# Part of a mixture of experts computed whole on TensorE, its gathers skipping those rows by a bound

## The chip, the cores and the metric

One core of one Trainium2 chip runs the whole kernel as one program. The metric is the device time of that program in microseconds (us). The time before is 2508.6 us, the median of 3 runs (2503.6 to 2512.05).

## What is computed

512 tokens of 1024 channels pass through two transformer blocks. The change is in the last layer of the second block. In this layer every token scores 128 keys twice for each of 8 heads, keeps the best 16 sums of two keys, and each pair of keys names one of 128 * 128 = 16384 experts. An expert is one row of 1024 numbers in `peer_u` and one in `peer_v`. Cut to what matters:

```
e1 = take_along_axis(i1, top_c // 16)        # first key, 0..127
e2 = take_along_axis(i2, top_c % 16)         # second key, 0..127
expert = e1 * 128 + e2                       # 8 heads x 16 per token
gate = softmax(top_s)
a = einsum("bcd,bchkd->bchk", h, peer_u[expert])
w = gate * gelu(a)
y = einsum("bchk,bchkd->bcd", w, peer_v[expert])
x = x + gate2 * y
```

All arrays are 32-bit floats. So a token reads 128 rows of `peer_u` and 128 rows of `peer_v`, each of 4 KB.

## The kernel before

The tokens are worked in two halves of two tiles of 128 tokens. `dense(hf)` is everything up to the key scores of a half; the expert layer of the first half runs beside `dense(1)`, and that of the second half runs after it, with nothing else left to do. This last stretch is what the change rewrites.

**One row of a list for 128 tokens.** Tokens stand on the 128 partitions. Gather number n (0 to 511 for each table, 256 to 511 in the second half) brings, for one head and one place of the list, the row that each of the 128 tokens of a tile wants: 128 rows of 4 KB, 512 KB. It is one indirect DMA of GpSimd (`gather`, L569 to L571; the profile's POOL). The text calls the 256 steps of the second half slots: slot s is gather and dot 256 + s.

**The u side.** `gather_u(n)` (L573) brings `peer_u` rows into a ring of buffers. `dot(n)` on VectorE (DVE, L1862 to L1872) multiplies them with the token's h2 and sums, one number per token. Every 32 dots, ScalarE (ACT) applies gelu, and `weigh` (L1874) multiplies by the gates.

**The v side.** `gather_v(n)` (L589) brings rows of `peer_v`, in an order of rows in which 4 gathers make a batch. `combine(b)` on TensorE (PE, L886 to L904) multiplies a batch by a small weight matrix and adds it into the PSUM banks `y_bank`. A v gather is issued `V_LAG` = 40 slots behind the u gather of the same number. The last 24 v gathers of the first half (six batches) are held back and issued in slots 8 to 31 of the second half, so that 280 v gathers and 256 u gathers lie in the last stretch.

**Buffers.** The rings hold 8 buffers for u and 8 for v while the dense part runs. In the last stretch they grow by `U_MORE` = 6 and `V_MORE` = 8 (the weights' ring and a dead activation region), so 14 and 16. `gather_u` waits for the dot that used its buffer, `gather_v` for the combine that used its own. All gathers are issued in one order on one engine (L601 to L611): four u, then four v, and a gather that waits holds up all behind it.

**Routing.** `route(r)` on DVE (L1801 to L1834) makes the list of one head of one tile: 16 routes in a half. Two run ahead of slot 0; in the kernel before, the rest run one in 16 slots. `gather_lists` and `turned_idx` (L1845, L1855) turn a pair of heads' lists into the v side's order by two small TensorE products (`turn_idx`, L868); `turned_idx` of the first pair of the second half stands behind dot 24.

**The order on each engine is written out ahead.** Pieces of expert work carry planned times, and `Between` (L231) lets an engine's stream take them up to a given time. Each engine executes its stream strictly in order, with semaphore waits between engines.

**Weights.** SP loads the dense layers' weights in chunks of 512 KB into `ring` (5 buffers); a chunk is 8 fp32 matmuls of 128x128 by 256 columns, or 4 of 512 columns (`mmw`, L636). The profile records each fp32 matmul twice, so a chunk is 16 records, and a combine of 8 matmuls too.

Of the kernel before, what the change touches and what calls it, by code (L numbers as in the profile page):

```python
# [49 lines left out]
FROM_PSUM = 32  # L50
# [7 lines left out]
U_MORE, V_MORE = 6, 8  # L58
U_WIDE, V_WIDE = HALF_ROWS + 2 * U_BUFS, HALF_ROWS


def slot_of(n, bufs, more, wide):

    m = n - wide
    if m < 0:
        return n % bufs, n // bufs
    k = m % (bufs + more)
    return k, m // (bufs + more) + (wide // bufs if k < bufs else 0)


def before_in_slot(n, bufs, more, wide):

    m = n - wide
    if m >= bufs + more:
        return n - bufs - more
    return n - bufs if m < bufs else None


def u_slot(n):
    return slot_of(n, U_BUFS, U_MORE, U_WIDE)  # L80


def v_slot(n):
    return slot_of(n, V_BUFS, V_MORE, V_WIDE)
# [18 lines left out]
for _name, _n in (("sinks", 8), ("b_f", 8), ("mla_q_g", QK - 64), ("mla_k_g", QK - 64)):  # L103
# [6 lines left out]
       "place": slice(1104, 1112), "group": slice(1112, 1128)}  # L110
N_CST = 1128
# [70 lines left out]

STAGES = ("norm0", "sgu", "qkv", "band", "sp", "branch0", "branch1", "branch2", "out", "norm1", "q_mem", "mem", "o_mem",
# [21 lines left out]
class Pace:  # L205
# [11 lines left out]
    def dot(self, n):  # L217
        if n >= HALF_ROWS:
            return math.inf
        first = self.mark[0, "pq"] + 12.0  # L220
        return first + self.HEAD * min(n, V_LAG) + self.BOTH * max(n - V_LAG, 0)

    def batch(self, b):
        i = N_CG * b + N_CG - 1
        if i >= HALF_ROWS - V_HELD:
            return math.inf
        last = HALF_ROWS - 1 - V_LAG
        return self.dot(V_LAG + min(i, last)) + max(i - last, 0) * self.TAIL + self.BEHIND
# [57 lines left out]
def build(nc, T, out):  # L286
    plan = attention_plan()
    pace = Pace()
    with ExitStack() as ctx:
# [23 lines left out]
        sq_next = region(F0 + 2048, KB, W)  # L313
# [42 lines left out]
        x_tok = region(F0, TH, D)  # L356
        rows_b = region(F0 + 2048, 3, D)
        sub_keys = region(F0 + 5120, 2 * HEADS, N_KEYS)
        qpT = region(F0 + 7168, KB, W)
        o2_tok = region(S0, TH, D)  # L360
        h2T = region(Z0, KB, W)

# [7 lines left out]
        u_buf = [u_rows[:, i, :] for i in range(U_BUFS)] + [ring[:, i, :] for i in range(RING)] + [region(Z0, D)]  # L370
        v_buf = [v_rows[:, i, :] for i in range(V_BUFS)] + [region(F0 + 2048 + i * D, D) for i in range(7)] + [region(Z0 + D, D)]
# [3 lines left out]
        score_of = [score_a[:, 0:2048], score_a[:, 2048:], region(X0, 2048), region(S0, 2048)]  # L375
        gates_raw = score_a[:, 0:GATES_EARLY * W].rearrange("p (a b) -> p a b", a=GATES_EARLY)
        sq_early = score_a[:, 2048:2048 + TH * HEADS * 64]
        x_back = score_a[:, 2048:].rearrange("p (a b) -> p a b", a=TH)
# [16 lines left out]
        nibble = cst[:, CST["nibble"]].bitcast(U32)  # L395
        at = [0]
# [33 lines left out]

        def row_of(hf, s):
            return mod[:, 2 + s, :] if hf == 0 else rows_b[:, s, :]
# [12 lines left out]
        turn_bank, y_bank = psum[4], psum[6:8]  # L445
# [4 lines left out]
        def o_bank(x):  # L450
# [11 lines left out]
                 "u_used gl_ready w_ready idx_turned idxT_ready w_turned wide_ready v_used y_freed y_ready stored "  # L462
                 "act_own dve_own").split()
# [3 lines left out]
        u_landed = [sem(f"u_landed{i}") for i in range(U_BUFS + U_MORE)]  # L467
        v_landed = [sem(f"v_landed{i}") for i in range(V_BUFS + V_MORE)]
# [5 lines left out]
        def _(sp):  # L474
# [13 lines left out]
            for hf in range(HALVES):  # L488
# [30 lines left out]
                if hf == 0:  # L519
                    sp.wait_ge(S["mla_saved"], 32)  # L520
                    sp.wait_ge(S["kv_saved"], 32)
                else:
                    sp.wait_ge(S["rows_saved"], 16)
                    sp.dma_start(region(F0 + 2048, 3 * D), rows_d.to_broadcast([P, 3 * D])).then_inc(S["rows_back"], 16)
# [9 lines left out]
            sp.wait_ge(S["routed"], TH * HEADS)  # L534
            sp.wait_ge(S["x2_saved"], 16)
            sp.dma_start(x_back, x2_d).then_inc(S["x2_back"], 16)
            for t in range(NT):
                sp.wait_ge(S["y_ready"], t + 1)
                sp.dma_start(out[t * P:(t + 1) * P, :], x_back[:, t, :] if t < TH else x_tok[:, t - TH, :]).then_inc(S["stored"], 16)
# [4 lines left out]
        def _(gp):  # L544
# [24 lines left out]
            def gather(rows_buf, table, slot, where, landed):  # L569
                gp.indirect_dma_start(rows_buf[slot], None, table,  # L570
                                      bass.IndirectOffsetOnAxis(ap=where, axis=0)).then_inc(landed[slot], 16)  # L571

            def gather_u(n):  # L573
# [7 lines left out]
                if n >= U_BUFS:  # L581
                    before = before_in_slot(n, U_BUFS, U_MORE, U_WIDE)
                    if before is not None:
                        gp.wait_ge(S["u_used"], before + 1)
                    else:
                        gp.wait_ge(S["lin_evacuated"], LIN[1]["end"])
                gather(u_buf, T["peer_u"], u_slot(n)[0], idx[:, t % 2, j:j + 1], u_landed)

            def gather_v(n):  # L589
# [4 lines left out]
                if n >= V_BUFS:  # L594
                    before = before_in_slot(n, V_BUFS, V_MORE, V_WIDE)
                    if before is not None:
                        gp.wait_ge(S["v_used"], before // N_CG + 1)
                    else:
                        gp.wait_ge(S["lin_evacuated"], LIN[1]["end"])
                gather(v_buf, T["peer_v"], v_slot(n)[0], idx_v[:, k % 4, col:col + 1], v_landed)  # L600
# [14 lines left out]
        def _(pe):  # L615
# [270 lines left out]
            def combine(b):  # L886
# [8 lines left out]
                if q == 0 and t >= 1:  # L895
                    pe.wait_ge(S["y_freed"], t)
                for half in range(2):
                    for s in range(N_CG):
                        lo = h % PH * WIDE + i * P + s * CG
                        slot, _ = v_slot(N_CG * b + s)  # L900
                        last = mm(y_bank[half][s * CG:(s + 1) * CG, :], w_wide[:, lo:lo + CG],  # L901
                                  v_buf[slot][:, half * 512:(half + 1) * 512],
                                  start=q == 0, stop=q == CG - 1, skip_group_check=True)
                last.then_inc(S["v_used"], 1)  # L904

            def experts():

                for k in range(NT * PAIRS):
# [6 lines left out]
                    for q in range(PER_PAIR):  # L915
                        ends_half = (k + 1) % (TH * PAIRS) == 0
                        if q == (4 if ends_half else 1) and k + 1 < NT * PAIRS:
                            yield math.inf if ends_half else pace.batch(b + q) + EARLY - 1.0
                            turn_idx(k + 1)
                        if q == PER_PAIR - 1 and k + 1 < NT * PAIRS:  # L920
                            yield pace.batch(b + q)
                            turn_w(k + 1)
                        yield pace.batch(b + q) + (FIRST if (b + q) % CG == 0 else 0.0)
                        combine(b + q)

# [303 lines left out]
            for hf in range(HALVES):  # L1229
                dense(hf)  # L1230
            experts_now[0].rest()
# [3 lines left out]
        def _(ac):  # L1235
# [118 lines left out]
            def gate_exp(k):  # L1354

                ac.wait_ge(S["gate_arg"], k + 1)
                g = gate_w[:, k % 2, :]
# [22 lines left out]
            def experts():  # L1380

                for k in range(NT * PAIRS):
                    b = PER_PAIR * k
                    yield pace.dot(PAIR * k + 20)
                    gate_exp(k)
                    yield pace.dot(PAIR * k + PAIR - 1) + 12.0
                    gelu(k)
                    yield pace.batch(b - 1) + 6.0 if b % (TH * CG) else pace.batch(b) - 6.0
# [3 lines left out]
            experts_now = Between(experts())  # L1392

# [4 lines left out]
            def dense(hf):  # L1398
# [10 lines left out]
                if hf == 0:  # L1409
                    ac.wait_ge(S["mem_in"], 16)  # L1410
                    square_pairs(memT)
                    ac.wait_ge(S["rstd_ready"], 1)
                for t in range(TH):
# [3 lines left out]
                else:  # L1417
                    ac.wait_ge(S["x2_saved"], 16)
# [206 lines left out]
                until(hf, "o2")  # L1625
                for t in range(TH):
# [4 lines left out]
                if hf == 0:  # L1631
                    ac.wait_ge(S["kv_saved"], 32)
# [16 lines left out]
                def key_scores(h):  # L1649
                    for t in range(TH):  # L1650
                        evac(score_of[TH * hf + t][:, 2 * h * P:2 * (h + 1) * P], width=2 * P)
# [13 lines left out]
            for t in range(TH):  # L1665
                for half in range(2):
                    ac.activation(psum[2 * t + half][:, :], h2_b[:, t, half * 512:(half + 1) * 512], ACT.Copy).then_inc(S["h2_copied"], 1)
# [654 lines left out]
```

## Time and profile before

| what | us |
|---|---|
| median of the runs, without the profiler | 2508.6 |
| lowest and highest run | 2503.6, 2512.05 |
| span of the profiled execution (the only time shown of it) | 2607.5 |
| TensorE busy over the span | 2023.8 |
| VectorE busy over the span | 1327.2 |
| GpSimd busy over the span | 1076.8 |

The span is the profiled execution's time from first to last instruction. It is 3.9% above the median of the runs, which are made without the profiler. Lines of the trace name the line of the kernel, the engine, the operation and the tiles (output <- inputs); "busy" is the time in which an instruction ran, and the words behind an arrow name what ended the wait before it. DMA share is the mean busy share of the core's 16 DMA engines. PEclk is TensorE's granted clock as a share of its full speed.

### The profile page before, as it was taken

To read this page: it belongs to the slowest core of one execution; us is meant where nothing else is said; L and a number is where in the kernel's file an instruction comes from. 1 tells how busy PE (TensorE), PEld (TensorE's weight loads), DVE (VectorE), ACT (ScalarE), POOL (GpSimd) and SP (SyncE) were. 2 spreads that over 40 slices of the span, in tenths; PEclk is the share of its full clock that TensorE was granted. 3 is DMA by queue.
4 is the path that set the end of the run, shared out by engine and by line. 5 is a ranking of instruction groups with operands and counts; after the bars stand their busy time and mean duration, and the time that the engine had idled before them with its cause. 6 is when DMAs were issued, how large, how long until landed. Compare 5 with 4: busy or idle time off the path is not lost.

```text
span 2607.5 us, 26629 instructions
## 1 busy us (share of the span) xinstructions
PE 2023.8 (78%) x9392; PEld 1389.1 (53%) x9392; DVE 1327.2 (51%) x2969; ACT 503.5 (19%) x1204; POOL 1076.8 (41%) x1090
## 2 busy tenths in 40 slices
PE   8999999999889879998999999798723344423435
PEld 6888788886568757775777764455500000000001
DVE  5554110013238965557645359553776566575660
ACT  3312232012532221133110123322200000000000
POOL 2110000000004545545555445554576666667665
PEclk9999999989889979999999889789856556556667
DMA  7586334434239969998999989878999999999998
GB/s 281 180 325 210 106 129 153 154 121 139 83 140 347 391 228 380 387 393 313 392 386 405 374 299 345 310 283 337 351 359 388 381 372 357 381 355 387 350 377 320
DMA packets 214998, 780.08 MB, mean 299 GB/s; under 512 B 23923, under 2 KB 26547, under 8 KB 213843
## 3 DMA queue, kind: packets, MB, share of 16 engines
q0 software_dynamic: 155120, 564.84, 56.8%
q1 hardware_dynamic: 57560, 208.49, 22.2%
q10 hardware_dynamic: 2187, 5.05, 0.6%
q8 instruction: 76, 1.25, 0.2%
q14 instruction: 55, 0.45, 0.0%
HBM read 771.70 MB, written 6.58 MB: 298 GB/s over the span
## 4 chain that ended last, share of the span: by engine, by line
PE 62%; issue 13%; DVE 12%; another core or an unknown queue 4%; POOL 4%; DMA 3%; ACT 2%; ACTq 0%; SPq 0%; POOLq 0%; DVEq 0%
PE bank L637 47%; PE bank L901 5%; POOL main L570 3%; PE bank L835 2%; PE bank L853 2%; DVE main L1871 2%; DMA main<-in_peer_v,idx_v 1%; DVE dots L1871 1%; PE bank L844 1%; DVE ring L1871 1%; ACT main L1248 1%; PE bank L719 1%; DMA ring<-in_w_stream 1%; DVE best_v L1817 1%
## 5 line engine op out<-in xcount | busy, mean ns | idle before, releaser
L637 PE MATMUL bank<-main,ring 128*128 128x256 f32 x4864 | 1083.7, 383 | 16.8 <-ACT main L1248 4.3
L637 PEld LDWEIGHTS bank<-main,ring 128*128 128x128 f32 x4864 | 924.8, 192 | 176.9 <-issue 44.4
L570 POOL DMA_INDIRECT main<-in_peer_v,idx_v x512 | 518.6, 1013 | 438.0 <-PE bank L901 244.5
L901 PE MATMUL bank<-main,w_wide 128*32 128x512 f32 x2048 | 397.0, 797 | 308.0 <-issue 152.3
L570 POOL DMA_INDIRECT main<-in_peer_u,idx x427 | 440.4, 1031 | 343.1 <-DVE dots L1871 169.0
L901 PEld LDWEIGHTS bank<-main,w_wide 128*32 128x32 f32 x2048 | 81.3, 133 | 565.7 <-issue 564.3
L1871 DVE CUSTOM_DVE_ANT_0 main<-h_a,main 128x1024 f32<-128x1024 f32 x256 | 313.7, 1225 | 101.2 <-DMA main<-in_peer_u,idx 87.6
L1248 ACT ACTIVATE main<-bank 128x256 f32<-128x256 f32 (+3 forms) x304 | 124.3, 421 | 716.4 <-PE bank L637 582.1
L637 PE MATMUL bank<-ring,main 128*128 128x512 f32 (+3 forms) x624 | 239.6, 537 | 9.7 <-DMA ring<-in_w_stream 7.4
L1871 DVE CUSTOM_DVE_ANT_0 main<-bank,main 128x1024 f32<-128x1024 f32 x144 | 176.3, 1224 | 59.2 <-remote 26.4
L637 PEld LDWEIGHTS bank<-ring,main 128*128 128x128 f32 x624 | 109.5, 196 | 112.9 <-issue 96.1
L565 POOL DMA_DIRECT2D main<-in_norm_g x1 | 0.5, 527 | 351.9 <-ACT small L1268 351.9
L1871 DVE CUSTOM_DVE_ANT_0 ring<-bank,ring 128x1024 f32<-128x1024 f32 x80 | 97.9, 1224 | 44.3 <-remote 19.5
L853 PE MATMUL bank<-main 128*128 128x64 f32 (+1 forms) x496 | 86.5, 311 | 29.6 <-ACT main L1341 10.3
L1710 DVE TENSOR_TENSOR main<-main 128x256 f32<-128x256 f32 x36 | 15.3, 426 | 183.5 <-ACT main L1458 169.6
L835 PE MATMUL bank<-main 128*128 128x256 f32 (+9 forms) x224 | 89.4, 487 | 24.3 <-issue 10.0
L563 POOL DMA_DIRECT2D main<-in_w_ada x48 | 25.3, 529 | 190.6 <-DVE main L1746 190.6
L853 PEld LDWEIGHTS bank<-main 128*128 128x128 f32 x496 | 77.7, 227 | 40.1 <-ACT main L1341 23.8
L570 POOL DMA_INDIRECT ring<-in_peer_u,idx x85 | 80.5, 947 | 34.9 <-issue 23.6
L1363 ACT ACTIVATE dots<-dots 128x32 f32<-128x32 f32 x16 | 3.7, 229 | 437.7 <-DVE dots L1871 221.3
L1327 ACT ACTIVATE main<-bank,small 128x256 f32<-128x256 f32 (+3 forms) x112 | 57.1, 510 | 147.3 <-DVE small L1772 70.2
L1772 DVE CUSTOM_DVE_ANT_0 bank<-bank,cst 128x128 f32<-128x128 f32 (+3 forms) x64 | 32.0, 500 | 89.8 <-PE bank L835 87.7
(253 smaller groups left out, 1534.1 us busy)
## 6 DMA issues: line engine op xcount, KB each, us to landing
ring<-in_w_stream SPq DMA_DIRECT2D x372, 512.0 KB
main<-in_w_ada POOLq DMA_DIRECT2D x48, 512.0 KB, 9.1
main<-in_peer_v,idx_v POOLq DMA_INDIRECT x512
main<-in_peer_u,idx POOLq DMA_INDIRECT x427
main<-in_sub_keys SPq DMA_DIRECT2D x2, 1024.0 KB
main<-rows_d SPq DMA_DIRECT2D x1, 1536.0 KB
ring<-in_peer_u,idx POOLq DMA_INDIRECT x85
main<-in_xT ACTq DMA_DIRECT2D x1, 1024.0 KB, 5.4
```

The lines of the kernel that those rows point to most:

```text
L570: gp.indirect_dma_start(rows_buf[slot], None, table, bass.IndirectOffsetOnAxis(ap=where, axis=0)).then_inc(landed[slot], 16)
L637: ins = pe.matmul(o, lhsT, rhs, **kw)
L719: last = mm(b[:, t:t + 1], sq[:, first + k, t * P:(t + 1) * P], ones[:, 0:1], start=k == 0 and t == 0, stop=k == nb - 1, skip_group_check= ...
L835: mm(s_bank[u % 2][:, 0:nk], q_of(x), k_of(x, b0 * P, nk), start=True, stop=True).then_inc(S["s_ready"], 1)
L844: last = pe.transpose(pt_bank[x["r"] % 2][:, j * P:(j + 1) * P], probs[:, u % 3, j * P:(j + 1) * P], ident)
L853: last = mm(o_bank(x)[:, x["h"] * dv:(x["h"] + 1) * dv], probsT[:, u % 2, j * P:(j + 1) * P], v_of(x, kb_), start=j == 0, stop=j == len(x[ ...
L901: last = mm(y_bank[half][s * CG:(s + 1) * CG, :], w_wide[:, lo:lo + CG], v_buf[slot][:, half * 512:(half + 1) * 512], start=q == 0, stop=q ...
L1248: ac.activation(dst, s, func, **kw).then_inc(S["lin_evacuated"], 1)
L1327: ac.activation(probs[:, u % 3, 0:nk], s_bank[u % 2][:, 0:nk], ACT.Exp, scale=neg_r[:, x["tl"]:x["tl"] + 1] if kind == "mem" else -1.0, bi ...
L1772: st(ve.tensor_tensor_reduce(out=s[:, 0:nk], in0=s[:, 0:nk], in1=causal, scale=1.0, scalar=3.0e38, op0=ALU.add, op1=ALU.min, accum_out=low ...
L1817: st(ve.max(best[:, 0:8], cand[:, :]))
L1871: st(ve.tensor_tensor_reduce(out=u_buf[slot], in0=h2, in1=u_buf[slot], scale=1.0, scalar=0.0, op0=ALU.mult, op1=ALU.add, accum_out=dots[:, ...
```

## The change

The second half treats experts whose first key is 88 or more (the upper 40 of 128 key blocks, 5120 experts) in another way, and the others as before.

- **Gathers skip.** Gathers of the second half carry a bound: an index above 11263 brings nothing. The number of gathers stays the same, and each dot still covers all 128 partitions; the weight of a skipped row is set to zero (in `weigh`).
- **Hidden blocks.** For each of the 40 key blocks SP loads 512 KB of `peer_u` (laid out on the host as weight chunks), and TensorE multiplies it with all 256 tokens of the half: 8 matmuls of 256 columns. ACT applies gelu into `hidden`.
- **Gates as a matrix.** For each token a small product of two one-hot matrices (first key times gate, 128x40; second key, 128x128) gives that token's gates for the 40 blocks. The 256 tokens go in 32 groups of 8 (`place_gates`). Per group DVE makes the first-key matrix in two operations of 320 elements (`one_of_e1`), ACT the second-key one in 9 operations (`one_of_e2`), and DVE multiplies the gates into `hidden` (`weigh_hidden`, 320 elements).
- **Output blocks.** For each of the 40 blocks SP loads 512 KB of `peer_v`, and TensorE adds hidden times block to both tiles' outputs: 4 matmuls of 512 columns, into the PSUM banks that the combines use.
- **Routing is denser.** The 14 routes left run one in 7.75 slots, over slots 1 to 110.
- **Order.** Hidden blocks are put in slots 1 to 79 (one in 2 slots), gate groups in slots 84 to 146 (one in 1.8), output blocks in slots 144 to 218 (one in 1.9).
- **Buffers.** Both gather rings stay at 8; the added buffers go. The held v gathers stay, without a bound.
- Smaller: tile 0's and 1's results are added to x2 read back one tile at a time; a dot reads h2 from PSUM from a tile's 17th row on (before: from the half's 33rd); some regions move, with waits for `x2_saved`, `kv_saved` and `routed` placed earlier on ACT.

```diff
+E_BLOCKS = 40
+E_FIRST = N_KEYS - E_BLOCKS
+GATHERED = E_FIRST * N_KEYS
+TG = 8
+A_FROM, A_STEP = 1.0, 2.0
+G_FROM, G_STEP = 84.0, 1.8
+Y_FROM, Y_STEP = 144.0, 1.9
...
+            def expert_blocks(of):
+                for j in range(E_BLOCKS):
+                    n = done[0]
+                    sp.wait_ge(S["w_used"], n - RING + 1)
+                    sp.dma_start(ring[:, n % RING, :], of(j)).then_inc(w_landed[n % RING], 16)
+                    done[0] += 1
...
-            def gather(rows_buf, table, slot, where, landed):
+            def gather(rows_buf, table, slot, where, landed, n):
+                kept = dict(bounds_check=GATHERED - 1, oob_is_err=False) if n >= HALF_ROWS else {}
                 gp.indirect_dma_start(rows_buf[slot], None, table,
-                                      bass.IndirectOffsetOnAxis(ap=where, axis=0)).then_inc(landed[slot], 16)
+                                      bass.IndirectOffsetOnAxis(ap=where, axis=0), **kept).then_inc(landed[slot], 16)
...
+            def hidden_block(j):
+                w = take()
+                if j == 0:
+                    pe.wait_ge(S["lin_evacuated"], LIN[1]["end"])
+                if j >= 2:
+                    pe.wait_ge(S["a_done"], j - 1)
+                for k in range(KB):
+                    last = mmw(e_bank[j % 2][:, 0:W], w[:, k * P:(k + 1) * P], h2T[:, k, :], start=k == 0, stop=k == KB - 1)
...
+            def place_gates(g):
+                pe.wait_ge(S["one_e2_ready"], g + 1)
+                pe.wait_ge(S["one_e1_ready"], g + 1)
...
+                for i in range(TG):
+                    last = mm(e_bank[g % 2][:, i * E_BLOCKS:(i + 1) * E_BLOCKS], one_e2[:, g % 2, i, :], one_e1[:, g % 2, i, :],
+                              start=True, stop=True)
...
+            def output_block(j):
+                w = take()
...
+                for t in range(TH):
+                    for half in range(2):
+                        last = mmw(y_of(TH + t)[half][:, :], hidden[:, j, t * P:(t + 1) * P], w[:, half * 512:(half + 1) * 512],
+                                   start=j == 0 and t == TH - 1, stop=False, skip_group_check=True)
...
+            for d in range(HALF_ROWS):
+                experts_now[0].until(LAST + d)
+                blocks_now.until(LAST + d)
...
+                for r in range(2, TH * HEADS):
+                    at_ = routed_at(r - 1) if r > 2 else 1.0
+                    for p, _ in enumerate(route(first + r)):
+                        yield LAST + at_ + PIECE * p
...
+                    st(ve.scalar_tensor_tensor(gates, e_all[:, k // PAIRS - TH, 0, c:c + PAIR], float(E_FIRST), gate_of(k), ALU.is_lt, ALU.mult))
```

## Rows read from the trace of the kernel before

**Rows 1.** Busy time by stage: stretch, its length, engines' busy time, clock, DMA share, GB/s.
```profile
core 0: us, PE busy (x) PEld busy (x) DVE busy (x) ACT busy (x) POOL busy (x), PEclk, DMA share, GB/s
1813.00:1868.00 55.00, 51.47 (x266) 42.37 (x266) 37.44 (x94) 8.46 (x24) 30.41 (x28) 0.97 0.94 363
1950.00:2450.00 500.00, 194.23 (x755) 43.72 (x756) 317.13 (x708) 17.89 (x30) 335.02 (x355) 0.60 0.97 374
2539.00:2607.00 68.00, 36.22 (x178) 7.47 (x178) 3.10 (x5) 0.55 (x2) 35.38 (x38) 0.73 0.86 326
```
**Rows 2.** GpSimd in order of time: neighbouring gathers, and the last one.
```profile
2484.95 0.94 POOL L570 DMA_INDIRECT main<-in_peer_v,idx_v  x1 [0.30 <-issue]
2486.20 0.93 POOL L570 DMA_INDIRECT main<-in_peer_v,idx_v  x1 [0.31 <-issue]
...
2593.24 0.93 POOL L570 DMA_INDIRECT main<-in_peer_v,idx_v  x1 [0.30 <-issue]
```
**Rows 3.** The chain that ended last: a gather's issue to landing, at the end.
```profile
2593.24 6.33 DMA main<-in_peer_v,idx_v
```
**Rows 4.** One 50 us stretch of busy time by stage (columns of rows 1).
```profile
1950.00:2000.00 50.00, 18.85 (x90) 4.15 (x91) 28.86 (x62) 0.00 (x0) 37.80 (x41) 0.64 1.03 410
```
**Rows 5.** VectorE in order of time: first and last piece of a route, then dots.
```profile
1801.71 0.29 DVE L1795 MAX8 small<-main 128x8 f32<-128x128 f32 x1 [6.64 <-ACT main L1248]
...
1810.78 0.18 DVE L1834 SCALAR_TENSOR_TENSOR idx<-small 128x16 uint32<-128x16 f32 x1
...
2112.94 1.22 DVE L1871 CUSTOM_DVE_ANT_0 ring<-bank,ring 128x1024 f32<-128x1024 f32 x1
2114.09 0.08 DVE L1871 DVE_READ_ACCUMULATOR2_ANT dots<- 128x1 f32 x1
2114.21 1.22 DVE L1871 CUSTOM_DVE_ANT_0 main<-bank,main 128x1024 f32<-128x1024 f32 x1
```
**Rows 6.** Groups of VectorE's instructions: operations of 256 and 512 elements.
```profile
L1815 DVE TENSOR_TENSOR cand<-small 128x256 f32<-128x256 f32 x12 | 5.1, 429 | 8.7 <-issue 5.0 <-DVE dots L1871 2.0 <-remote 1.6
L1832 DVE TENSOR_TENSOR onehot<-onehot,top_i 128x512 f32<-128x512 f32 x13 | 9.0, 692 | 3.1 <-issue 2.0 <-DVE onehot L1830 0.7
```
**Rows 7.** The chain that ended last in the dense part: a combine, then five weight chunks.
```profile
1314.51 1.85 PE bank L901 x16
1316.36 17.46 PE bank L637 x80
```
**Rows 8.** TensorE in order of time where the last stretch begins.
```profile
1868.60 3.64 PE L901 MATMUL bank<-main,w_wide 128*32 128x512 f32 x32
1872.17 0.62 PE L874 MATMUL bank<-cst,placed_e 128*128 128x16 f32 x4
1881.02 3.64 PE L901 MATMUL bank<-main,w_wide 128*32 128x512 f32 x16 [8.23 <-DMA main<-in_peer_v,idx_v]
```
**Rows 9.** Groups of instructions: matmuls of 40 columns; ACT of 1024 elements (L1640).
```profile
L637 PE MATMUL bank<-ring,main 128*128 128x40 f32 x64 | 7.5, 283 | 0.0
L1640 ACT ACTIVATE main<-main 128x1024 f32<-128x1024 f32 x4 | 4.2, 1057 | 14.9 <-DVE main L2209 14.9
L1375 ACT ACTIVATE w_wide<-bank 128x128 f32<-128x128 f32 x14 | 3.9, 277 | 201.1 <-remote 92.2 <-issue 78.1 <-PE bank L883 24.6
```
**Rows 10.** Busy time in stretches of the dense part (columns of rows 1).
```profile
650.00:1100.00 450.00, 403.65 (x1938) 307.83 (x1937) 259.74 (x653) 125.68 (x330) 159.56 (x149) 0.93 0.74 276
1150.00:1200.00 50.00, 37.15 (x179) 27.36 (x180) 39.43 (x94) 17.86 (x46) 24.61 (x23) 0.85 0.84 306
1700.00:1800.00 100.00, 86.59 (x387) 49.00 (x385) 46.21 (x84) 24.82 (x52) 48.04 (x45) 0.85 0.84 312
1850.00:1900.00 50.00, 26.55 (x141) 15.82 (x140) 32.98 (x77) 9.33 (x19) 34.81 (x33) 0.78 0.96 373
```
**Rows 11.** VectorE: `turned_idx` behind dot 24 of the second half.
```profile
1895.69 0.19 DVE L1860 CAST idx_v<-bank 128x32 uint32<-128x32 f32 x1 [0.32 <-DVE best_i L1818]
```
**Rows 12.** GpSimd: plain load (L563); gathers (L570) shortest, median and longest, ns.
```profile
L563 POOL DMA_DIRECT2D main<-in_w_ada x48 | 25.3, 529 | 190.6 <-DVE main L1746 190.6
...
L570 POOL DMA_INDIRECT main<-in_peer_v,idx_v x212: 932/937/1871, 1905.3 to 2511.0; - x106
```

More of the change, by code:

```diff
@@ L581, in gather_u @@
                 if n >= U_BUFS:
[L582 to L587, printed above, removed]
+                    gp.wait_ge(S["u_used"], n - U_BUFS + 1)
+                gather(u_buf, T["peer_u"], u_slot(n)[0], idx[:, t % 2, j:j + 1], u_landed, n)
             def gather_v(n):
@@ L594, in gather_v @@
                 if n >= V_BUFS:
[L595 to L600, printed above, removed]
+                    gp.wait_ge(S["v_used"], (n - V_BUFS) // N_CG + 1)
+                gather(v_buf, T["peer_v"], v_slot(n)[0], idx_v[:, k % 4, col:col + 1], v_landed, n)
             for hf in range(HALVES):
@@ new lines, in experts @@
+                yield pace.dot(0) - 12.0
+                for r in range(2):
+                    for _ in route(r):
+                        yield pace.dot(0)
+                gather_lists(0)
+                gate_args(0)
+                routing = None
+                for n in range(HALF_ROWS):
+                    k, j = n // PAIR, n % PAIR
+                    yield pace.dot(n)
+                    dot(n)
+                    if j == 4 and k:
+                        weigh(k - 1)
+                    if j % TOPK == 6 and n // TOPK + 2 < TH * HEADS:
+                        routing = route(n // TOPK + 2)
+                    if j % TOPK >= 6 and routing is not None:
+                        yield pace.dot(n) + 1.3
+                        next(routing, None)
+                    if j == 24:
+                        turned_idx(k)
+                    if j == PAIR - 2 and k + 1 < TH * PAIRS:
+                        for _ in routing:
+                            pass
+                        gather_lists(k + 1)
+                        gate_args(k + 1)
+                    if n == ROWS_PER_TILE + V_LAG + 4:
+                        finish(0)
@@ new lines, in weigh_hidden, with expert_blocks @@
+            def weigh_hidden(g):
+                at_ = g * TG
+                ve.wait_ge(S["g_ready"], g + 1)
+                if g == 0:
+                    ve.wait_ge(S["a_done"], E_BLOCKS)
+                part = hidden[:, :, at_:at_ + TG]
+                st(ve.tensor_tensor(part, part, e_bank[g % 2][:, 0:TG * E_BLOCKS].rearrange("p (i e) -> p e i", i=TG), ALU.mult), S["w_made"])
+            def expert_blocks():
+                for g in range(TH * GROUPS + 2):
+                    if g < TH * GROUPS:
+                        yield place_at(g) - 2.0
+                        one_of_e1(g)
+                    if g >= 2:
+                        yield place_at(g - 2) + 2.0
+                        weigh_hidden(g - 2)
```

350 lines of the change are left out of this document (242 added, 108 removed).

## The prediction

> **What bounds the kernel now.** I read the busy time by stage first, to find the stretch that the change touches. Up to about 1868 us the dense part runs; then TensorE is at 0.60 of its clock and busy for 194 of 500 us, while the DMA engines are at 0.97 [rows 1]. So the last stretch is bound by transfers, not by an engine that computes. From 1813 us to the last issue at 2593 us it brings 536 gathers of 512 KB.
>
> Next the GpSimd timeline, for how much else is near: gathers follow each other every 1.245 us, 0.94 busy and 0.30 of issue [rows 2]. Two gathers per slot are 2.49 us of GpSimd. The transfer of one takes 0.524 MB / 374 GB/s = 1.40 us at the mean rate and 1.28 us at the best stretch's 410 GB/s [rows 1, 4]; two are 2.56 to 2.80 us. So GpSimd stands only 3 to 11% behind the DMA engines, and this decides most of what follows.
>
> Then the VectorE timeline: a dot every 1.27 us, a route 9.25 us from first to last piece [rows 5]. One route in 16 slots makes 1.27 + 0.58 + 0.1 (gates and lists, some eight operations of at most 0.43 us in 32 slots, an estimate from [rows 6]) = 1.95 us per slot: free now. TensorE's combine is 1.85 us at full clock and 3.64 at half [rows 7, 8], once in 4 slots: free too.
>
> **The change, part by part.**
>
> *Bytes.* Counted on the reference's inputs, 30.5% of the second half's rows have a first key of 88 or more (23 to 55 of the 128 in a gather). 512 gathers lose 156 gathers' worth; 80 blocks come in. Net 76 transfers of 512 KB, at 1.28 to 1.40 us: 97 to 106 us less DMA time. I take 1.34, the middle of two rows of the same stretch.
>
> *GpSimd.* The number of gathers does not fall. What a bound does to the issue time no row shows. It is the same instruction as in [rows 12], so I take 0.94 us again; the ends are the plain load's 0.53 us (a gather without any index work) and the longest gather's 1.87. So 2.49 us per slot remains and becomes the floor wherever DMA falls below it.
>
> *Price of a hidden or output block:* 17.46 / 5 = 3.49 us at full clock [rows 7]. 80 blocks are 279 us of TensorE, beside a stretch in which it was mostly idle. *Gate groups:* 64 records of 40 columns took 7.5 us, so 16 records take 1.9 us; 32 groups, 60 us [rows 9]. ACT needs 8 x 0.28 + 1.06 = 3.3 us per group of 1.8 slots (4.5 us) [rows 9]: hidden by the gathers. *VectorE:* 320 elements lie between 0.43 and 0.69 us [rows 6]; by their slope 0.49, three per group with gaps 1.58 us, 0.88 per slot of the gate stage.
>
> The sum, slot by slot, each stage at its dearest engine:
>
> 1. **Start.** TensorE frees itself at 1868.6 us [rows 8]; VectorE is by then near slot 16. In the kernel before it combines two held batches at once and turns the lists at 1872. Now the plan puts five hidden blocks ahead of the first held combine and nine ahead of the list turn at slot 19: 9 x 3.49 + 2 combines (3.7 to 5.6) = 35 to 37, so the turn comes at about 1905. Behind the waiting `turned_idx` stand all later dots; behind the gather waiting for the held combine, 18 us late, stand the u gathers. Slot 24 comes at 1908, 12 us later than before [rows 11].
> 2. **Slots 24 to 84.** VectorE 1.27 + 9.25/7.75 + 0.1 = 2.57; GpSimd 2.49; DMA (2 x 0.695 + 0.5) x 1.34 = 2.53; TensorE 3.49/2 + 1.85/4 + 0.03 = 2.24. 60 x 2.57 = 154: 2062.
> 3. **84 to 110.** Routes and gate groups meet: VectorE 2.57 + 0.88 = 3.45. 26 x 3.45 = 90: 2152.
> 4. **110 to 144.** GpSimd 2.49 (VectorE 2.25). 34 x 2.49 = 85: 2237.
> 5. **144 to 220.** DMA (1.39 + 0.526) x 1.34 = 2.57; GpSimd 2.49; TensorE 3.49/1.9 + 0.46 + 0.03 = 2.33. 76 x 2.57 = 195: 2432.
> 6. **To the end.** 27 slots of two gathers (the u gathers run 8 ahead), then 40 v gathers: 94 x 1.245 = 117: 2549. From the last issue to the end of the span 14 us, as now [rows 2]: 2563.
> 7. **Fewer buffers.** With 8 v buffers a batch may be issued only when the one two before it is combined: 6.3 us of landing [rows 3], 2 of combine, against 5 us of issue for the batch between: up to 3 us for each of the last ten batches, less as the transfers are smaller. I take 8 of 0 to 30: 2571. In the steady stages 8 buffers are 20 us of lead against about 13 (four v issues, landing, dot), so no stall of their own; for several engines within 5% of each other in stages 2 to 5 I add 2% of 524, 10 us: 2581.
>
> Moved waits on ACT, the read-back in two parts and the earlier PSUM copies cost nothing: their transfers land tens of us earlier or lie beside stage 1.
>
> So the span goes from 2607.5 to 2581, by -26.5 us. The runs without the profiler stand at 2508.6 / 2607.5 = 0.962 of it; -25.5 us gives **2483**.
>
> *A rule weighed against the trace.* TensorE has two clock levels, 1.2 and 2.4 GHz. The granted mean was 0.93 of the upper one at 90% busy, 0.85 at 74 and 87%, 0.78 at 53%, 0.60 at 39% [rows 1, 10]; stages 2 and 5 want TensorE for 87 and 91% at full clock, so at 0.92 it stays just below the bound. The Trainium skill (TensorE: Matmul & The Clock Gate, Part 1: The HAM clock gate) says that the lower level is the default and that recent activity releases the upper one. If activity kept it released throughout, the sum would be the same 2483 and rival A would fall away; the rows at 74 to 87% busy do not show that.
>
> **The rivals.**
>
> *A. TensorE becomes the bound, as its clock stays lower: slower.* For: rows at 74 to 87% busy show 0.85, and every wait for a block or a combine lowers it. Against: a TensorE that is late is busier, and at 90% it had 0.93. At 0.78 stage 2 takes 2.87 and stage 5 2.99 us per slot: 18 + 32 = 50 us, span 2631, **2531**. It decides from 0.83 down, where it eats the 26.5 us; at 0.85 the result is about 2500.
>
> *B. The bound makes a gather dearer on GpSimd: slower.* With x us more, the sum grows by 434x - 11 (stages 2, 4, 5, 6). Break-even at x = 0.08; at 0.2 it is 76 us, **2556**. For: the row's own spread reaches 1.87. Against: the same instruction.
>
> *C. A gather gets cheaper.* Skipped rows save 0.305 of the 0.41 us by which a gather exceeds a plain load [rows 12], 0.125. Stages 4 and 6 gain 20 us; 2 and 5 are held by others: **2464**.
>
> *D. The bound does not free transfer time* (skipped rows still occupy the engines). DMA is then 3.35 and 3.38 us per slot in stages 2 and 5: +47 + 62, +15 elsewhere: **2602**. Against it only the words of the change; no row shows it.
>
> *E. The transfer rate does not reach the best stretch's:* at the 363 GB/s at which gathers and weights ran side by side [rows 1] a gather takes 1.44 us; stages 2 and 5 gain 10 + 15 us, **2507**, no change. Against it the 410 GB/s of [rows 4]. The Trainium skill (DMA: Bandwidth & Descriptors, Where 436 GB/s comes from) puts a core's limit to HBM at about 358 GB/s; by that a gather takes 1.46 us, an estimate, and the result is 2511, but the row of 410 lies above that limit.
>
> **How the numbers follow.** 0.3%, 7.5 us, is what a measurement here can tell from no change. Forecast 0.43 (0.39 faster, 0.04 same: larger losses of coupling); its own range is 2455 to 2510. A 0.24 (0.05 same, at a clock of 0.85). B 0.15 (0.03 same). C 0.09. D 0.07. E 0.02, same. Faster 0.48, same 0.14, slower 0.38. The range leaves out D, the tails of A and B above 2560 and what lies below C with all losses gone: 2440 to 2560.
>
> **What would show it.** Right: DMA share in the last stretch falls from 0.97 to about 0.9 or below; L570's lines keep 1.245 us from issue to issue, with GpSimd unbroken in stages 4 and 6; `turned_idx` of the first pair comes near 1908; the densest VectorE lies around 2060 to 2150. Wrong: gathers of another length (B, C); bytes of the gather queue not lower by 30% (D); a clock below 0.83 with TensorE over 95% busy (A).

## The result, and the profile after

The changed kernel takes 2572.81 us (median of 4 runs, 2568.9 to 2581.42), the kernel before 2510.32 beside it (4 runs, 2503.6 to 2514.5): a ratio of 1.0258, 95% interval 1.0222 to 1.0293. It is slower, by 62.5 us, where 2483 and a gain were forecast.

The profiled execution after has a span of 2579.6 us; its own time is 2581.42, span plus 1.8. The forecast's sum by stages ended at 2581 us of span. So the sum came out (in part by luck, as shown below), and the step behind it, from a span to a time of the runs, did not: the profiled execution shown ahead of the prediction (span 2607.5) was itself some 97 us slower than that kernel's usual ones, as the first experiment shows.

Busy time by stage, the stretches of the sum (columns as in [rows 1]):

```profile
1813.00:1868.00 55.00, 54.44 (x281) 45.27 (x280) 36.00 (x91) 13.60 (x29) 28.38 (x27) 1.00 0.87 329
1868.00:1950.00 82.00, 71.04 (x349) 51.40 (x348) 74.04 (x194) 10.26 (x22) 53.68 (x55) 0.92 0.98 373
1950.00:2062.00 112.00, 94.62 (x479) 66.26 (x477) 102.50 (x264) 31.08 (x71) 82.45 (x83) 0.86 0.98 367
2062.00:2152.00 90.00, 65.82 (x357) 44.79 (x361) 84.83 (x190) 56.74 (x141) 56.39 (x56) 0.63 0.74 230
2152.00:2237.00 85.00, 78.13 (x386) 51.08 (x379) 61.18 (x111) 50.13 (x125) 66.41 (x62) 0.63 0.83 261
2237.00:2432.00 195.00, 174.51 (x618) 66.86 (x616) 97.10 (x164) 1.79 (x7) 148.99 (x152) 0.95 1.00 372
2432.00:2580.00 148.00, 59.58 (x296) 12.92 (x296) 41.52 (x69) 1.34 (x5) 92.98 (x94) 0.70 0.77 248
```

Each stage but the last has a nearly full engine, and not always the same one: VectorE (third busy column) is busy for 84.83 of 90 us where routes and gate groups meet; from 2237 to 2432 GpSimd issues gathers without a break, one in 1.295 us (the 152 of the row count those cut by the stretch's ends). TensorE's clock, of 2.4 GHz, is 0.86 and more in the stages that multiply blocks, and 0.63 in the two stages of the gate groups; in the second of these it is busy for 78.13 of 85 us.

GpSimd in order of time, in that late stage, against [rows 2]:

```profile
2242.71 0.99 POOL L611 DMA_INDIRECT main<-in_peer_u,idx  x1 [0.30 <-issue]
2244.01 0.99 POOL L611 DMA_INDIRECT main<-in_peer_u,idx  x1 [0.30 <-issue]
```

A gather with a bound takes 0.99 us and not 0.94: 1.295 from issue to issue. The gather queue's row (packets, MB, share of the 16 engines), first from the page of the kernel before, traced anew below, then from the page of after, shows that the bound does free bytes; the row of the gates' matmuls shows that these take longer than costed:

```profile
q0 software_dynamic: 155120, 564.84, 57.8%
...
q0 software_dynamic: 155120, 483.03, 50.8%
...
L992 PE MATMUL bank<-score_a,main 128*128 128x40 f32 x512 | 94.5, 364 | 34.5 <-DVE main L2168 21.1
```

### The profile page after: what moved, and what is told of

Read it like the earlier page. It is cut to its first block and busy times, and to the rows that moved or that the text cites. A ratio compares the mean times of both kernels' runs of the same rounds, so it can differ in the third digit from the quotient of the medians.

```text
span 2579.6 us, 30780 instructions
## 1 busy us (share of the span) xinstructions
PE 2303.9 (89%) x10870; PEld 1639.8 (64%) x10870; DVE 1375.6 (53%) x3073; ACT 632.9 (25%) x1536; POOL 1104.1 (43%) x1090
## 3 DMA queue, kind: packets, MB, share of 16 engines
q0 software_dynamic: 155120, 483.03, 50.8%
## 5 line engine op out<-in xcount | busy, mean ns | idle before, releaser
L670 PE MATMUL bank<-main,ring 128*128 128x256 f32 x5504 | 1224.7, 383 | 11.2 <-ACT main L1620 5.0
L670 PEld LDWEIGHTS bank<-main,ring 128*128 128x128 f32 x5504 | 1044.3, 191 | 201.9 <-issue 51.2
L611 POOL DMA_INDIRECT main<-in_peer_u,idx x512 | 540.7, 1056 | 386.3 <-DVE dots L2036 195.8
L934 PE MATMUL bank<-main,w_wide 128*32 128x512 f32 x2048 | 311.1, 734 | 142.4 <-DMA main<-in_peer_v,idx_v 136.2
L670 PE MATMUL bank<-ring,main 128*128 128x512 f32 (+3 forms) x944 | 383.5, 559 | 8.1 <-DVE main L2218 7.3
L2036 DVE CUSTOM_DVE_ANT_0 main<-bank,main 128x1024 f32<-128x1024 f32 x224 | 274.2, 1224 | 146.5 <-issue 128.7
L670 PEld LDWEIGHTS bank<-ring,main 128*128 128x128 f32 x944 | 168.8, 194 | 196.6 <-issue 181.4
L934 PEld LDWEIGHTS bank<-main,w_wide 128*32 128x32 f32 x2048 | 64.1, 124 | 303.5 <-issue 301.6
L992 PEld LDWEIGHTS bank<-score_a,main 128*128 128x128 f32 x512 | 91.2, 277 | 57.4 <-issue 42.1
L992 PE MATMUL bank<-score_a,main 128*128 128x40 f32 x512 | 94.5, 364 | 34.5 <-DVE main L2168 21.1
L886 PEld LDWEIGHTS bank<-main 128*128 128x128 f32 x496 | 78.6, 229 | 31.4 <-ACT main L1443 24.8
L1525 ACT ACTIVATE main<-cst,score_a 128x128 f32<-128x128 f32 x256 | 78.1, 388 | 42.9 <-PE bank L992 42.9
```

The source lines that it names most:

```text
L611: gp.indirect_dma_start(rows_buf[slot], None, table, bass.IndirectOffsetOnAxis(ap=where, axis=0), **kept).then_inc(landed[slot], 16)
L670: ins = pe.matmul(o, lhsT, rhs, **kw)
L886: last = mm(o_bank(x)[:, x["h"] * dv:(x["h"] + 1) * dv], probsT[:, u % 2, j * P:(j + 1) * P], v_of(x, kb_), start=j == 0, stop=j == len(x[ ...
L934: last = mm(y_of(t)[half][s * CG:(s + 1) * CG, :], w_wide[:, lo:lo + CG], v_buf[slot][:, half * 512:(half + 1) * 512], start=q == 0 and t ...
L992: last = mm(e_bank[g % 2][:, i * E_BLOCKS:(i + 1) * E_BLOCKS], one_e2[:, g % 2, i, :], one_e1[:, g % 2, i, :], start=True, stop=True)
L1525: last = ac.activation(one_e2[:, g % 2, i, :], keys, ACT.Abs, bias=turned[t][:, 2 * P + at_ + i:2 * P + at_ + i + 1])
```

## The experiments

**The kernel before, traced once more.** No edit.

> The kernel before, unchanged, traced once more. Theory 1: the traced execution that the prediction worked from was a slow one, and in the usual ones the last stretch is paced by GpSimd's issue (536 gathers at 1.245 us are 667 us, and 1813 + 667 + 14 = 2494). Then this trace has a span within 0.5% of the time of its own run, near 2510 us, gathers in the last stretch follow each other every 1.25 to 1.30 us nearly without a break, and their transfers move over 400 GB/s. Theory 2: tracing slows this kernel by 4% and the other hardly. Then the span is again near 2600 us beside a time near 2510.

2512.51 us, span 2510.7. Busy time by stage of the new trace, the stretch that stands in [rows 1]:

```profile
1950.00:2450.00 500.00, 180.53 (x804) 38.34 (x804) 337.09 (x738) 21.47 (x36) 368.55 (x390) 0.61 1.03 409
```

390 gathers in 500 us against 355, at 409 GB/s against 374: 1.282 us each. GpSimd's 1.245 stands 3% behind, not "3 to 11%". That is some 56 of the 97 us. The other 40 lie ahead of slot 24: TensorE is free for the held combines 42 us earlier, at 1826.88 us and not at 1868.60 [rows 8], as its timeline shows:

```profile
1825.00 1.95 PE L1216 MATMUL bank<-main 128*128 128x128 f32 x16
1826.88 3.64 PE L901 MATMUL bank<-main,w_wide 128*32 128x512 f32 x32
1830.45 0.62 PE L874 MATMUL bank<-cst,placed_e 128*128 128x16 f32 x4
```

Why that one execution was slow stays open. With this trace the loss can be laid out along the slots. VectorE's `turned_idx` stands behind dots 24, 56, 88 and so on; its starts in us (in brackets: since the one before). The first row is the end of TensorE's last matmul of the dense part (L1216 above, L1313 in the changed kernel):

| slot | before, new trace | after | lost since the row above |
|---|---|---|---|
| end of the dense part | 1827.0 | 1833.4 | 6.4 |
| 24 | 1855.3 (28.3) | 1883.1 (49.7) | 21.4 |
| 56 | 1934.4 (79.1) | 1968.6 (85.5) | 6.4 |
| 88 | 2018.2 (83.8) | 2058.5 (89.9) | 6.1 |
| 120 | 2101.0 (82.8) | 2153.5 (95.0) | 12.2 |
| 152 | 2183.9 (82.9) | 2240.7 (87.2) | 4.3 |
| 184 | 2268.9 (85.0) | 2323.4 (82.8) | -2.2 |
| 216 | 2351.8 (82.9) | 2407.8 (84.3) | 1.5 |
| 248 | 2433.2 (81.4) | 2487.2 (79.4) | -2.0 |
| end of span | 2510.7 (77.5) | 2579.6 (92.4) | 14.9 |

These are 68.9 us between the spans. The first 6.4 say nothing of the change: leaving out the trace ahead of the prediction, the dense part ends between 1815.7 and 1833.4 us in all traces of this case, at 1827.3 us in the mean for the kernel before and at 1827.3 for the changed one (runs below included), and the trace of after has the latest end. The medians of the runs are 62.5 us apart. Three places make up the rest: the start 21, slots 24 to 152 29, the end 15; slots 152 to 248 give back 3.

**Fewer buffers alone**, in the kernel before.

```diff
-U_MORE, V_MORE = 6, 8
+U_MORE, V_MORE = 0, 0
```

> The kernel before with both gather rings left at 8 buffers in the last stretch (the change's size). Theory 1 (GpSimd's issue is the bound, and 8 slots of lead cover the landing): 2510 to 2530 us, ratio 1.000 to 1.008. Rival (the depth of the rings was what kept the transfers flowing, and the change's loss is the depth): 2550 us or more, ratio 1.016 or over.

2528.32 us, ratio 1.007 (1.0036 to 1.0105). Its marks lie within 5 us of the new trace's up to slot 248 (2436.5); from there to the end of the span (2533.5) it takes 97.0 us instead of 77.5. Fewer buffers cost at the end and nowhere else.

**The bound alone**, in the kernel before; rows above the bound are left out of the result.

```diff
...
-                                      bass.IndirectOffsetOnAxis(ap=where, axis=0)).then_inc(landed[slot], 16)
+                                      bass.IndirectOffsetOnAxis(ap=where, axis=0), **kept).then_inc(landed[slot], 16)
...
```

(`kept` is `bounds_check=88 * N_KEYS - 1, oob_is_err=False` from gather 256 on, nothing before.)

> The kernel before with the change's bound on the second half's gathers and nothing else of the change; the rows above the bound are left out of the result. Theory 1: fewer bytes buy nothing, and the gather that carries a bound takes 0.05 us longer (0.99 against 0.94 in the trace of after), 512 x 0.05 = 26 us: 2525 to 2540 us, ratio 1.006 to 1.012. Rival (transfers are the bound, as the trace of before said): 30% fewer bytes bring the stretch down to GpSimd's floor, 2490 us or less, ratio under 0.993.

2511.06 us, ratio 0.9995 (0.997 to 1.002): neither time came. The same stretch as above:

```profile
1950.00:2450.00 500.00, 179.84 (x804) 39.09 (x804) 337.16 (x738) 21.47 (x36) 382.99 (x385) 0.60 0.85 280
```

Bytes fall by 32% (409 to 280 GB/s) and nothing is gained: GpSimd's 1.299 us per gather takes over where the transfers' 1.282 stood.

**The changed kernel without the bound.**

```diff
-                kept = dict(bounds_check=GATHERED - 1, oob_is_err=False) if n >= HALF_ROWS else {}
+                kept = {}
```

> The changed kernel with the bound taken away: the gathers bring all 128 rows, the weights of the upper rows are still zero, so the result is the same. If transfers hold the changed kernel's stages with block loads (2.5 transfers per slot at 1.28 us = 3.2 us against 2.57): +36 and +48 us, less 26 us for the cheaper gather, about 2630 us, ratio to before 1.045 to 1.055. If only GpSimd, VectorE and TensorE hold it: 2540 to 2550 us, ratio 1.012 to 1.016.

2656.57 us, ratio 1.0594 (1.0551 to 1.0638). Busy time by stage, two stages with block loads:

```profile
1950.00:2062.00 112.00, 81.95 (x393) 52.87 (x393) 77.07 (x201) 13.67 (x31) 61.54 (x65) 0.86 1.03 409
2237.00:2432.00 195.00, 158.09 (x529) 59.48 (x522) 80.10 (x137) 1.57 (x6) 117.42 (x125) 0.90 1.03 408
```

Here the transfers hold the block stages, at the same 409 GB/s. So the bound is worth 84 us inside the changed kernel. That makes room for the blocks' loads; against the kernel before nothing of it is left.

**Gates normalised later.** VectorE's timeline of the changed kernel shows a wait at slot 7 that the kernel before does not have:

```profile
1819.37 0.17 DVE L1996 SCALAR_TENSOR_TENSOR idx<-cst 128x16 uint32<-128x16 f32 x1
1836.58 0.18 DVE L2043 TENSOR_REDUCE small<-cst 128x2 f32<-128x32 f32 x1 [17.04 <-ACT cst L1460]
```

It waits for ScalarE's exponential, which stands behind the dense part's last copies. The edit puts that normalisation behind the next route.

```diff
-                    if r % PH == 0:
-                        norm_gates(TH * PAIRS + r // PH - 1, S["gates_done"])
+                    if r == 3 or (r % PH == 0 and r > 2):
+                        norm_gates(TH * PAIRS + (0 if r == 3 else r // PH - 1), S["gates_done"])
```

> Theory 1: the changed kernel is 28 us behind at slot 24 because VectorE, in slot 7, waits 17.0 us for ScalarE's exponential of the first pair's gates, which stands behind the dense part's last copies. With that normalisation 8 slots later the first turned_idx moves from 1883 to 1868-1875 us, and the whole by as much: 2558-2565 us, 1.0195-1.022 of the kernel before. Rival: the nine hidden blocks on TensorE hold the turn of the list anyway (1869 us in the changed kernel), the dots only queue at slot 24 instead of slot 7, turned_idx stays within 4 us of 1883 and the time within 4 us of 2573.

2581.21 us, ratio 1.0268 (1.0218 to 1.0317); the first `turned_idx` at 1877.5, 5.6 us earlier, of which 2.9 are an earlier end of the dense part. My theory falls: 17 us of waiting are gone and nothing is won. The rival is right that the hidden blocks hold the start, but not by the turn of the list. This is TensorE's order in the changed kernel:

```profile
1831.42 1.95 PE L1313 MATMUL bank<-main 128*128 128x128 f32 x16
1833.93 17.50 PE L670 MATMUL bank<-main,ring 128*128 128x256 f32 x80 [0.56 <-ACT score_a L1350]
1851.36 1.93 PE L934 MATMUL bank<-main,w_wide 128*32 128x512 f32 x16
...
1869.19 0.51 PE L907 MATMUL bank<-cst,placed_e 128*128 128x16 f32 x4
```

Five hidden blocks, 17.50 us, stand ahead of the first held combine (L934), and nine ahead of the list's turn (L907). `turned_idx` comes 14 us after that turn, and 11 us after it in this run (turn at 1866.3), so it does not wait for it. What holds the start here is the combine: GpSimd, no longer late itself, waits for it with a v gather, the u gathers stand behind that one, and the dot for the first of them (issued at 1855.69 us, landed at 1863.12) comes 13.58 us late:

```profile
1850.68 0.95 POOL L611 DMA_INDIRECT main<-in_peer_v,idx_v  x1 [17.65 <-PE bank L934]
...
1863.24 1.23 DVE L2036 CUSTOM_DVE_ANT_0 main<-bank,main 128x1024 f32<-128x1024 f32 x1 [13.58 <-issue]
```

**Hidden blocks later as well**, in slots 21 to 80, with the last edit kept.

```diff
-A_FROM, A_STEP = 1.0, 2.0
+A_FROM, A_STEP = 21.0, 1.5
...
```

> As the run before, and hidden blocks in slots 21 to 80 (one in 1.5) instead of 1 to 79 (one in 2). Theory 1: held combines and the first list's turn are then as early as in the kernel before, turned_idx comes at 1855-1862 us, and of the 28 us at least 20 are won: 2548-2555 us, 1.015-1.018 of the kernel before. Rival: TensorE, with 3.49/1.5 + 0.49 = 2.8 us per slot at full clock, becomes the bound of slots 24 to 80 and gives back half or more: 2560-2575 us.

2568.23 us, ratio 1.0233 (1.0185 to 1.0281). Both were right in part. The first `turned_idx` comes at 1853.0, 30 us earlier. 13 of these are an earlier end of the dense part (1820.7); from there to slot 24 it takes 32.2 us instead of 49.7, so 17 of the start's 21 us are won. But slots 56 to 120 take 195.6 us instead of 184.9, and the median keeps 5 us. Busy time by stage shows TensorE without a pause up to slot 56:

```profile
1853.00:1935.00 82.00, 82.00 (x417) 65.12 (x416) 77.52 (x198) 14.23 (x30) 55.47 (x56) 1.00 1.01 389
1935.00:2032.00 97.00, 89.53 (x474) 65.46 (x474) 82.02 (x213) 27.63 (x65) 66.19 (x67) 0.93 0.99 375
```

**Gate groups behind the routes**, in the changed kernel (and ScalarE's second `to_psum` ahead of group 13, so that it keeps its slot).

```diff
-G_FROM, G_STEP = 84.0, 1.8
-Y_FROM, Y_STEP = 144.0, 1.9
+G_FROM, G_STEP = 112.0, 1.6
+Y_FROM, Y_STEP = 168.5, 1.9
...
```

> Gate groups in slots 112 to 166 instead of 84 to 146, output blocks from 168 instead of 144. Theory 1 (routes and gate groups clash on VectorE in slots 84 to 110): the 95.0 us from slot 88 to slot 120 become 83-87 and the time falls by 8 to 15 us, 1.019-1.022 of the kernel before. Rival (another engine or the transfers hold that stretch, or the work only moves): the 95.0 us stay above 91, or slots 120 to 184 take as much more, and the time is within 5 us of 2573.

2559.52 us, ratio 1.0195 (1.0147 to 1.0242). Slots 88 to 120 take 83.3 us instead of 95.0, and 56 to 88 take 83.0 instead of 89.9. In the last of these slots lie the changed kernel's first gate groups: 3.5 us of VectorE's work, and 3.5 us in which it waits for ScalarE's copy of the turned lists (L1516). Slots 120 to 184 take 168.4 instead of 170.0. VectorE's clash is real and its time does not only move: 20 us come back between these slots, 13 in the median.

**Blocks loaded in 16 of 1024 numbers**, in the changed kernel.

```diff
-                    sp.dma_start(ring[:, n % RING, :], of(j)).then_inc(w_landed[n % RING], 16)
+                    sp.dma_start(ring[:, n % RING, 0:16], of(j)[:, 0:16]).then_inc(w_landed[n % RING], 16)
```

> The 80 blocks are loaded only in their first 16 numbers of each partition's 1024 (the products are then of old data): the transfers of the blocks are left out, TensorE's, ScalarE's and VectorE's work stays. Theory 1 (transfers and GpSimd together hold the block stages): slots 24 to 88 take 166-169 us instead of 175.4 (GpSimd's floor, 2.59 per slot), slots 152 to 216 165-167, and the time falls by 10 to 20 us. Rival (TensorE, at a lower clock, or VectorE holds slots 24 to 88): these stay at 172 us or more, and the time falls by less than 8 us.

2570.1 us in one run. Slots 24 to 88 take 169.1 us (82.6 and 86.5), 152 to 216 167 as before, 88 to 120 95.2. With 42 MB of loads gone, 6 us are won where blocks and routes meet, at the edge of what was expected for GpSimd's floor, and none later. By this one run the blocks' loads are nearly free in the changed kernel.

**The ring as v buffers at the end**, in the changed kernel: `v_slot` and its wait as in the kernel before, with `V_MORE, V_WIDE = 5, 448`, the buffers in `ring`, and the first use of each waiting for `blocks_done`.

> The changed kernel, with the ring's 5 chunk buffers as further v buffers from gather 448 of v on (behind the last output block): 13 instead of 8. Theory 1: the end is held by the 8 v buffers; from the last turned_idx to the end of the span it takes 92.4 us in the changed kernel, 77.5 in the kernel before with 16 buffers, 97.0 in that with 8. So 79-85 us here, all earlier marks as they were, 2560-2566 us, 1.019-1.023 of the kernel before. Rival (the end is late because VectorE and TensorE come to it late, not for want of buffers): it stays above 89 us, and the time within 4 us of 2573.

2559.85 us, ratio 1.019 (1.0143 to 1.0237). From slot 248 to the end of the span it takes 78.6 us instead of 92.4. GpSimd's waits from slot 248 on, of the changed kernel (engine, line and what it waited for: us in total, times, longest):

```profile
POOL main L611 <- PE bank L934: 15.6, 6, 3.9
```

and of this one, where the same wait has all but gone (0.6 us more on the ring's buffers):

```profile
POOL main L625 <- PE bank L952: 0.9, 3, 0.3
```

The wait by itself is no price: the kernel before has 17.9 us of it in its 77.5, but only 36 gathers left to issue at slot 248, where these two have 51.

**All four edits together**, with hidden blocks in slots 21 to 99 (one in 2) and `V_WIDE` 456.

> Gates normed later, hidden blocks in slots 21 to 99 (one in 2), gate groups from 112, output blocks from 168, and the ring's buffers for v at the end. Theory 1 (start 28, VectorE clash 20, end 12-15 us make up the loss, and they add): turned_idx of the first pair at 1853-1857 us, no stretch of 32 slots after it above 87 us, end 79-85 us, 2515-2530 us, 1.001-1.008 of the kernel before; not faster than it, as GpSimd's 1.295 us per gather with a bound is 2.59 per slot, what the transfers took in the kernel before. Rival (hidden blocks so late that TensorE or the routes hold slots 24 to 100, as in the run with one in 1.5 slots): 56 to 120 stay above 90 us each, 2540 us or more.

2518.6 us (10 runs), ratio 1.0026 (1.0003 to 1.0048). The first `turned_idx` comes at 1862.0, later than expected (32.2 us behind the end of the dense part, as in the run with hidden blocks from slot 21); then no 32 slots take over 85.1 us, and the end takes 78.8. The three places add up: of 62.5 us all but 7 are back. The medians of the single runs do not, as 5 (hidden blocks), 13 (gate groups) and 13 us (ring) make 31: with one hidden block in 2 slots and not in 1.5, slots 56 to 120 no longer give back what the start wins. What is left is no gain: two gathers of 1.295 us are 2.59 per slot, 82.9 us in 32 slots, which is what the kernel before takes.

**Most rows skipped, and none**, in the kernel before. The first keeps only first keys 0 to 15 in the second half and leaves the rest out; the second has its bound above every index. The edit of the first, against the run with the bound alone:

```diff
-                kept = dict(bounds_check=88 * N_KEYS - 1, oob_is_err=False) if n >= HALF_ROWS else {}
+                kept = dict(bounds_check=16 * N_KEYS - 1, oob_is_err=False) if n >= HALF_ROWS else {}
```

> The kernel before, with a bound that keeps only the rows of first keys 0 to 15 in the second half (the rest are left out). Theory 1: GpSimd's issue, 1.295 us per gather, holds every slot, whatever the bytes: marks 82.8-83.2 us apart, 2505-2515 us, as with the bound at 88. And a skipped row still costs the DMA engines nearly half of a row's time, as the bound at 88 took 31% off GB/s (409 to 280) but 17% off the DMA share (1.03 to 0.85): here the share stays above 0.4 with GB/s below 100. Rival 1: with the bytes gone, a gather also gets cheaper on GpSimd (below 0.96 us), and the time falls below 2490 us. Rival 2: a skipped row costs the DMA engines nothing, and the share falls in step with GB/s, below 0.25.

> The kernel before, with a bound above every index in the second half: nothing is left out. Theory 1 (the bound's price is 0.05 us of GpSimd per gather, bytes apart): 0.99-1.01 us per gather, 1.295 us from issue to issue, 390 gathers at that against transfers of 1.282: 2510-2520 us, 1.000-1.004 of the kernel before. Rival (the price hangs on rows being skipped): 0.94-0.95 us per gather and the time as before, 0.998-1.000.

2511.32 us in one run, and 2508.97 with a ratio of 1.0008 (0.9977 to 1.0039). The stretch from 1950 to 2450 us, where most rows are skipped:

```profile
1950.00:2450.00 500.00, 179.38 (x804) 38.89 (x799) 337.19 (x738) 21.48 (x36) 383.03 (x385) 0.60 0.22 49
```

and where none is:

```profile
1950.00:2450.00 500.00, 182.05 (x826) 39.64 (x830) 332.41 (x730) 21.76 (x37) 383.25 (x384) 0.60 1.02 405
```

The v gathers of the same stretch, shortest, median and longest in ns, first with most rows skipped, then with none (without a bound the median was 937 [rows 12]):

```profile
L571 POOL DMA_INDIRECT main<-in_peer_v,idx_v x194: 986/990/1419, 1953.2 to 2449.8; - x194
L571 POOL DMA_INDIRECT main<-in_peer_v,idx_v x200: 986/990/1466, 1949.5 to 2448.9; - x100
```

At 49, 280 and 405 GB/s alike GpSimd issues 384 or 385 gathers in 500 us. The bound's price is 0.05 us whether it skips or not, and with it bytes are worth nothing in the kernel before. Of the skipped rows' cost I had expected a DMA share above 0.4; it is 0.22, so that part fell.

## Why the prediction was wrong

**The step that failed** is the last of the sum: "The runs without the profiler stand at 2508.6 / 2607.5 = 0.962 of it; -25.5 us gives 2483." The factor was taken for something that holds for any kernel. It was the slowness of one execution: the two later traces of the two kernels stand within 2 us of their own times. Set against a span of 2510.7, the same sum forecasts a loss of 70 us; 68.9 were measured between the spans.

**The same slowness sat in the terms.** "97 to 106 us less DMA time" was priced at 374 to 410 GB/s and read as room to gain. In the usual execution the transfers take 1.282 us per gather and GpSimd 1.245, so 0.074 us per slot, 18 us in 240 slots, were to be had at most. [rows 4] showed the 410 GB/s; I averaged its rate with the slow stretch's 374. The Trainium skill (DMA: Bandwidth & Descriptors, Where 436 GB/s comes from) puts a core's HBM side at about 358 GB/s; the trace disagrees, with 409 GB/s over 500 us. The Trainium skill (Perfetto Trace Analysis, Roofline) says that a single active core can pull more than that share, bounded at about 435; with that the trace agrees.

**Terms that hit and missed.** From the forecast's stages and the marks of after:

| stretch | forecast, us | after, us |
|---|---|---|
| slot 24 reached at | 1908 | 1883.1 |
| 24 to 88 (60 x 2.57 + 4 x 3.45) | 168.0 | 175.4 |
| 88 to 120 (22 x 3.45 + 10 x 2.49) | 100.8 | 95.0 |
| 120 to 152 (24 x 2.49 + 8 x 2.57) | 80.3 | 87.2 |
| 152 to 216 (64 x 2.57) | 164.5 | 167.1 |
| 216 to 248 (4 x 2.57 + 28 x 2.49) | 80.0 | 79.4 |
| 248 to the end, coupling and buffers in it | 79.4 | 92.4 |

The 1.4 us between sum and span are partly luck: slot 24 came 25 us earlier than forecast, as the dense part ended 35 us earlier and the start took 10 us longer than costed, and the rest took 23 us more.

- *Start:* TensorE's part was right: the first held combine comes 18 us and the list's turn 36 us behind the dense part, as costed. VectorE's part was not. I had it waiting for the turn and slot 24 passed 3 us after it, 39 us behind the dense part; it came 14 us after it, 49.7 behind. Against the kernel before that is a loss of 21 us, where 12 were costed. A wait I had costed at nothing, VectorE's for ScalarE's exponential, took 17 us; without it the wait for the held combine takes its place.
- *VectorE in slots 84 to 110:* right in place and kind; 20 us came back between the slots (13 in the median) when the gate groups were moved, where (3.45 - 2.59) x 26 makes 22; 3.5 of the 20 were a wait for ScalarE that I had not costed.
- *Fewer buffers:* 8 us costed, 14 to 20 measured, by combines that GpSimd waits for.
- *Gate matmuls:* 94.5 us instead of 60, and little of it on the path: slots 120 to 152, where TensorE is busy for 78.13 of 85 us, lose 4 us.

**The rivals.** B was true at x = 0.05, which by its own formula makes 434 x 0.05 - 11 = 11 us (the formula breaks even at 0.086, not at 0.08); I gave it 0.15, and the sum took the bound's price as nothing. A did not decide in the changed kernel (clock 0.86 to 0.95 in the block stages; of the losses behind slot 24 only the 4 us in slots 120 to 152 look like TensorE's, and no run tested that), but it shows where hidden blocks were packed tighter, from slot 21. C is excluded, a gather never got cheaper. D is excluded for the bytes: 564.84 - 483.03 MB is 30.5% of the 268 MB that 512 gathers would bring; in time it holds in part, as with the bound alone the DMA share fell less than the bytes (1.03 to 0.85, 409 to 280 GB/s). E is excluded by 409 GB/s.

**Could a version win?** None of the changed kernels run here does; the best is 0.26% slower. A bound on every second gather only, in the some 80 slots behind slot 24 without block loads, would make 2.54 instead of 2.59 us per slot, by an estimate from these durations 4 us: less than the 7 us that are missing. It was not tried. Every kernel here issues the same number of gathers, which is what sets GpSimd's floor; fewer gathers were not tried either.

## What to carry to other kernels

When a traced execution is slower than every run, its excess belongs to that execution and is no factor for another kernel: cost both kernels from the best stretch's rates and hold the forecast against the runs' time. Bytes taken off a bound transfer are worth only the distance to the next engine's floor, with the price that the edit itself adds to that engine; here 0.05 us per gather closed a gap of 0.04. And work put on an idle engine costs what stands behind it in that engine's order, so its slot matters more than its length.

## What the runs showed of the hardware

A bound on an indirect gather costs GpSimd 0.05 us, skipped rows or not. A skipped row does not vanish from the queue: the gather queue has 155120 packets in the kernels with and without the bound. With a bound that skips nothing the DMA share was 1.02 at 405 GB/s. With the bound at 88 it was 0.85 at 280 GB/s, 31% fewer bytes. With 88% of the rows skipped it was 0.22 at 49 GB/s (88% by the packets under 512 bytes in that stretch, 49500 against 6166 where none is skipped, of 384 gathers' 49152 rows). The kept 12% would take 0.12 of it, so a skipped row costs about (0.22 - 0.12) / 0.90 = 0.11 of a row's time, by an estimate. The bound at 88 alone would give about 0.46; why the two differ stays open.
